# Gathering the tokens of eight experts of 48 places at a time in place of four of 64, in a two-layer trunk with a mixture of experts

## The edit

The gather is made for four pairs, eight experts, at once. CAP is 48, so one gather has 8 x 48 = 384 columns in `sel` and `xgT`, with one bank of PSUM for each of the eight blocks of features, three banks in turn; a layer has two gathers in place of four. A pair's products still read 64 columns from each expert's start (SEAT), of which the last 16 are the next expert's places; the choice matrix that puts rows back has zeros there. The loops of all engines go over four pairs. The next gather's `sel` is made in the first of four pairs. GpSimd's copy now waits until TensorE has done one more job of the mixer (J_XB). Of the first loads, norm1's gain is halved and its right half comes behind the second tile of x. The routers' weights, and some buffers, are laid out anew. The core of the diff:

```diff
-CAP = 64
+CAP = 48
+SEAT = 64
 PAIRS = NE // 2
-NPASS = T // CAP
+NPASS = -(-T // CAP)
+OCT = 4
+SPREAD = 8 * CAP
...
-        xgT = blk(12, 2).rearrange("p (c s) -> p c s", c=DC)
-        selw = blk(14, off=512, width=512).rearrange("p (t s) -> p t s", t=NT)
-        silu_g = blk(15, width=FF)
+        xg0 = 12 * BLK + NT * SPREAD + 2 * T
+        xgT = arena[:, xg0:xg0 + DC * SPREAD].rearrange("p (c s) -> p c s", c=DC)
+        behind_xgT = arena[:, xg0 + DC * SPREAD:xg0 + DC * SPREAD + SEAT - CAP]
+        selw = left(1, 2 * NT * P).rearrange("p (t s) -> p t s", t=NT)
         hTs, hs = left(0, FC * P), left(0, FF, FC * P)
+        silu_g = left(0, FF)
...
         def gather_bank(r):
 
-            return (slotp[0][:, 512:1024], slotp[0][:, 0:512], M0[:, 512:1024], slotp[0][:, 512:1024])[r]
+            return (slotp[0][:, 512:512 + SPREAD], slotp[0][:, 0:SPREAD], M0[:, 512:512 + SPREAD])[r % 3]
...
             sp.dma_start(cst[:, 0:NFIRST], const[:, 0:NFIRST]).then_inc(consts_in, 16)
             for t in range(NT):
                 sp.dma_start(xs[:, t, :], x_tiles[:, t, :]).then_inc(x_in[t], 16)
-                if t == 0:
-                    sp.dma_start(gain_b[:, :], gain1[0]).then_inc(gain1_in, 16)
+                cols = slice(t * 512, (t + 1) * 512)
+                sp.dma_start(gain_b[:, cols], gain1[0, :, cols]).then_inc((gain1_in, gain1_right)[t], 16)
...
-                    with sp.Fori(start + PAIRS, end, 2) as it:
-                        for c in range(QUAD):
+                    with sp.Fori(start + PAIRS, end, OCT) as it:
+                        for c in range(PER_OCT):
                             sp.wait_ge(half_used, 6 * it + max(c - RING + 1, 0) + USED_BASE)
                             settle(sp)
-                            couple(quad_slot(c), it // 2 % (PAIRS // 2) * 2 + c // 6, c % 6 // 2, c % 2)
+                            couple(oct_slot(c), it // OCT % (PAIRS // OCT) * OCT + c // 6, c % 6 // 2, c % 2)
...
-                keep_busy(3)
+                keep_busy(3 if l else 1)
...
-                def gather(quad, r):
-
-                    bank = gather_bank(r)
-                    if r == 3:
-                        pe.wait_ge(xg_sb, 4 * quad + 1)
-                    for c2 in range(2):
-                        cc = 2 * r + c2
-                        o = bank[:, c2 * 256:(c2 + 1) * 256]
-                        for t in range(NT):
-                            for k, part in enumerate((hn_hi, hn_lo)):
-                                last = mm(o, part[:, t, cc * P:(cc + 1) * P], sel[:, t, :],
-                                          start=t == k == 0, stop=t == NT - 1 and k == 1)
+                def gather_tile(r, t):
+
+                    for k, part in enumerate((hn_hi, hn_lo)):
+                        last = mm(gather_bank(r), part[:, t, r * P:(r + 1) * P], sel[:, t, :],
+                                  start=t == k == 0, stop=t == k == 1, skip_group_check=True)
+                    return last
+
+                def gather(octet, r):
+
+                    if r >= 3:
+                        pe.wait_ge(xg_sb, DC * octet + r - 2)
+                    for t in range(NT):
+                        last = gather_tile(r, t)
                     last.then_inc(xg_ps, 1)
...
                 pe.wait_ge(hot_first.sem, hot_first.at(l, 1))
                 for r in range(3):
                     gather_tile(r, 0)
-                pe.wait_ge(sel_hot, start // 2 + 1 + l)
+                pe.wait_ge(sel_hot, start // OCT + 1 + l)
                 for r in range(3):
-                    pe.wait_ge(hn_lo_ready.sem, hn_lo_ready.at(l, NT + r))
+                    pe.wait_ge(hn_lo_ready.sem, hn_lo_ready.at(l, NT + r // 2))
                     gather_tile(r, 1).then_inc(xg_ps, 1)
-                gather(start // 2, 3)
+                pe.wait_ge(hn_lo_ready.sem, hn_lo_ready.at(l, NT + 2))
+                for r in range(3, DC):
+                    gather(start // OCT, r)
 
                 def weights(c, q, it, late):
 
-                    slot = quad_slot(c) if late else q % RING
+                    slot = oct_slot(c) if late else q % RING
                     pe.wait_ge(loaded[slot], couple_loaded_late(l, it, c) if late else couple_loaded(l, start, q))
                     return slot_mem(l, slot).rearrange("p (e n) -> p e n", e=2)
 
-                def pair(it, odd, n=None, first=False):
-
-                    late = n is None
-                    it0 = it - odd if late else None
+                def pair(it, at4, n=None, first=False):
+
+                    late, odd = n is None, at4 % 2
+                    it0 = it - at4 if late else None
                     for stage in range(2):
                         for h in range(2):
                             idx = 2 * stage + h
-                            wv = weights(6 * odd + idx, None if late else 6 * n + idx, it0, late)
-                            if late and not odd and idx == 0:
+                            wv = weights(6 * at4 + idx, None if late else 6 * n + idx, it0, late)
+                            if late and at4 == 0 and idx == 0:
                                 pe.wait_ge(y_lo_ready, 3 * it + Y_BASE)
                             for cc in range(4 * h, 4 * h + 4):
                                 if stage == 0 and cc % 4 == 0:
-                                    pe.wait_ge(xg_sb, it // 2 * 4 + cc // 2 + 2)
+                                    pe.wait_ge(xg_sb, it // OCT * DC + cc + 4)
                                 for i in range(2):
-                                    at = (2 * odd + i) * CAP
-                                    last = mm(M0[i * CAP:(i + 1) * CAP, stage * FF:(stage + 1) * FF],
-                                              xgT[:, cc, at:at + CAP], wv[:, i, cc % 4 * FF:(cc % 4 + 1) * FF],
+                                    at = cc * SPREAD + (2 * at4 + i) * CAP
+                                    last = mm(M0[i * SEAT:(i + 1) * SEAT, stage * FF:(stage + 1) * FF],
+                                              arena[:, xg0 + at:xg0 + at + SEAT],
+                                              wv[:, i, cc % 4 * FF:(cc % 4 + 1) * FF],
                                               start=cc == 0, stop=cc == DC - 1)
...
-                for n in range(PAIRS - 2):
-                    if n % 2 == 0 and n:
-                        pe.wait_ge(sel_hot, (start + n) // 2 + 1 + l)
-                        for r in range(4):
-                            gather((start + n) // 2, r)
-                    pair(start + n, n % 2, n, first=n == 0)
-                    if n == PAIRS - 4:
...
+                for n in range(PAIRS - OCT):
+                    pair(start + n, n, n, first=n == 0)
+                    if n == 2:
                         pe.wait_ge(pairs_known, l + 1)
                         settle(pe)
                         end = pe.value_load(pairs_end[0:1, 0:1], min_val=PAIRS * (l + 1), max_val=DEPTH * NPASS * PAIRS)
-                with pe.Fori(start + PAIRS - 2, end, 2) as it:
-                    pe.wait_ge(sel_hot, it // 2 + 1 + l)
-                    for r in range(4):
-                        gather(it // 2, r)
-                    pair(it, 0)
-                    pair(it + 1, 1)
+                with pe.Fori(start + PAIRS - OCT, end, OCT) as it:
+                    pe.wait_ge(sel_hot, it // OCT + 1 + l)
+                    for r in range(DC):
+                        gather(it // OCT, r)
+                    for at4 in range(OCT):
+                        pair(it + at4, at4)
                 last_mix(end, end // 2)
...
                 for t in range(NT):
                     pool.wait_ge(hT_lo_half.sem, hT_lo_half.at(l, t + 1))
                     pool.wait_ge(taken[t].sem, taken[t].at(l, 1))
+                pool.wait_ge(job_done.sem, job_done.at(l, J_XB + 1))
                 for own, time, ready in ((hT_hi, tT_hi, parity_hi), (hT_lo, tT_lo, parity_lo)):
...
                     cols = slice(half * 512, (half + 1) * 512)
+                    if l == t == 0 and half == 1:
+                        dve.wait_ge(gain1_right, 16)
...
-                hot = sel[:, :, :].rearrange("p t (e s) -> p t e s", e=4)
+                hot = sel[:, :, :].rearrange("p t (e s) -> p t e s", e=8)
 
                 def choose(e, base):
                     v.tensor_tensor(hot, c("iota")[:, bass.ds(base, CAP)].unsqueeze(1).unsqueeze(1)
-                                    .broadcast_to((P, NT, 4, CAP)),
-                                    rank2[:, bass.ds(e, 4), :].rearrange("p e t -> p t e").unsqueeze(3)
-                                    .broadcast_to((P, NT, 4, CAP)), ALU.is_equal).then_inc(sel_hot, 1)
-
-                def weigh(it, e):
-                    dve.wait_ge(sel_hot, it // 2 + 1 + l)
-                    v.tensor_tensor(selw.rearrange("p t (e s) -> p t e s", e=4), hot,
+                                    .broadcast_to((P, NT, 8, CAP)),
```

(186 more changed lines are left out.)

14 lines of the change are left out of this document (6 added, 8 removed).

## What the kernel has to compute

```python
D_MODEL = 1024; SEQ = 256; DEPTH = 2; N_EXPERTS = 16; N_GROUPS = 4; TOP_K = 2; EXPERT_FF = 512
...
def moe_ffn(h, router_w, router_b, w_gate, w_up, w_down):
...
    gmask = jnp.any(gsel[..., None] == jnp.arange(N_GROUPS), axis=-2)
    emask = jnp.repeat(gmask, EXPERTS_PER_GROUP, axis=-1)
    topw, topi = lax.top_k(jnp.where(emask, scores, -jnp.inf), TOP_K)
...
    def expert_rows(args):
        xb, e = args
        return (jax.nn.silu(xb @ w_gate[e]) * (xb @ w_up[e])) @ w_down[e]
...
def reference(x, positions, norm1_gain, w_in, ...):
    for l in range(DEPTH):
        h = rmsnorm(x, norm1_gain[l])
        x = x + mixer_block(h, positions, w_in[l], ...)
        h = rmsnorm(x, norm2_gain[l])
        x = x + moe_ffn(h, router_w, router_b, w_gate[l], w_up[l], w_down[l])
    return x
```

## The kernel as it stood

| what | before |
|---|---|
| time, median of 3 runs (lowest to highest) | 1096.16 us (1095.97 to 1096.69) |
| profiled execution: time, and span of the core | 1096.19 us, 1094.4 us |
| TensorE matmuls busy | 1075.6 us (98%) |
| VectorE, ScalarE, GpSimd busy | 574.5 us (52%), 469.4 us (43%), 13.5 us (1%) |
| moved | 313.67 MB, mean 287 GB/s |
| TensorE's granted clock, mean | 0.999 of full speed |
| chain that ended last | PE 94%, DVE 3%, ACT 1%, issue 1%, DMA 1% |

### Profiler output for the unedited kernel

The page is one execution under the profiler, slowest core; times in us unless marked ns, Lnnn a source line. Parts: engine busy times, 40 slices in busy tenths (PEclk is TensorE's granted clock), DMA queues, the critical chain, the costliest instruction groups (busy, mean ns, idle before and its releaser), DMA issues.

```text
span 1094.4 us, 14420 instructions
## 1 busy us (share of the span) xinstructions
PE 1075.6 (98%) x5828; PEld 745.8 (68%) x5828; DVE 574.5 (52%) x915; ACT 469.4 (43%) x766; POOL 13.5 (1%) x9
## 2 busy tenths in 40 slices
PE   7999999999999999999989999999999999999998
PEld 6998888888876344434479988888888853434433
DVE  7669774556565123223286687745575642323222
ACT  5677565566543001001266856655655521010101
POOL 2000000000000000000020000000000000000000
PEclk9999999999999999999999999999999999999999
DMA  9544544253796999999964354452449979999995
GB/s 372 218 154 174 199 166 154 77 231 154 305 427 268 431 429 428 426 428 429 422 238 184 128 220 154 154 190 80 191 159 378 393 307 430 425 428 428 429 426 229
DMA packets 24531, 313.67 MB, mean 287 GB/s; under 512 B 3216, under 2 KB 3344, under 8 KB 6032
## 3 DMA queue, kind: packets, MB, share of 16 engines
q1 hardware_dynamic: 24192, 312.74, 70.2%
q10 hardware_dynamic: 272, 0.00, 0.0%
HBM read 311.68 MB, written 1.05 MB: 286 GB/s over the span
## 4 chain that ended last, share of the span: by engine, by line
PE 94%; DVE 3%; ACT 1%; issue 1%; DMA 1%; SPq 0%; DVEq 0%; ACTq 0%
PE slot L724 36%; PE M L1092 20%; PE slot L1124 10%; PE slot L707 8%; PE slot L950 3%; PE slot L1019 2%; PE slot L1042 1%; PE M L907 1%; PE M L884 1%; PE M L1042 1%; PE slot L647 1%; PE slot L974 1%; PE M L858 1%; PE slot L1111 1%; PE M L897 1%
## 5 line engine op out<-in xcount | busy, mean ns | idle before, releaser
L1569 DVE TENSOR_TENSOR w_lo<-ring,w_hi 128x1024 fp32r<-128x1024 f32 x198 | 239.6, 1231 | 143.0 <-ACT w_hi L1185 142.5
L1185 ACT ACTIVATE w_hi<-ring 128x1024 fp32r<-128x1024 f32 x200 | 207.5, 1053 | 97.9 <-PE slot L724 67.7
L724 PE MATMUL slot<-w_hi,hT_hi 128*128 128x512 f32 x480 | 191.3, 399 | 0.0
L724 PE MATMUL slot<-w_lo,hT_hi 128*128 128x512 f32 x480 | 187.2, 390 | 0.0
L724 PE MATMUL slot<-w_hi,hT_lo 128*128 128x512 f32 x480 | 186.9, 389 | 0.0
L2025 DVE TENSOR_TENSOR ring_down<-arena,M 128x512 f32<-128x512 f32 x16 | 11.0, 687 | 200.1 <-PE M L1092 200.1
L724 PEld LDWEIGHTS slot<-w_lo,hT_hi 128*128 128x128 f32 x480 | 90.1, 188 | 19.5
L724 PEld LDWEIGHTS slot<-w_hi,hT_hi 128*128 128x128 f32 x480 | 90.2, 188 | 18.3 <-issue 0.8
L724 PEld LDWEIGHTS slot<-w_hi,hT_lo 128*128 128x128 f32 x480 | 90.3, 188 | 18.0 <-issue 0.5
L1092 PE MATMUL M<-arena 128*64 128x512 f32 x352 | 78.1, 593 | 0.0
L707 PE MATMUL slot<-tT_hi,w_hi 128*128 128x256 f32 x256 | 73.4, 287 | 1.7 <-DVE w_lo L1569 1.7
(11 more groups left out here) (334 smaller groups left out, 1671.4 us busy)
## 6 DMA issues: line engine op xcount, KB each, us to landing
ring<-in_w_mix SPq DMA_DIRECT2D x48, 2048.0 KB, 7.8
arena<-in_w_gate SPq DMA_DIRECT2D x12, 2048.0 KB, 19.4
ring<-in_w_down SPq DMA_DIRECT2D x12, 2048.0 KB, 21.7
arena<-in_w_up SPq DMA_DIRECT2D x10, 2048.0 KB, 19.0
ring<-in_w_gate SPq DMA_DIRECT2D x10, 2048.0 KB, 19.8
arena<-in_w_down SPq DMA_DIRECT2D x8, 2048.0 KB, 17.8
ring<-in_w_up SPq DMA_DIRECT2D x8, 2048.0 KB, 20.5
ring_params<-in_w_gate SPq DMA_DIRECT2D x4, 2048.0 KB, 19.1
```

The lines of the kernel that those rows point to most:

```text
L724: last = mm(o[:, t * 512:(t + 1) * 512], h[:, 2 * n + cc, t * P:(t + 1) * P], w[:, cc * 512:(cc + 1) * 512], start=n == cc == k == 0, stop ...
L1185: A(piece_of(w_hi, i), source(l, i), ACT.Copy).then_inc(hi_ready.sem, 1)
L1569: v.tensor_tensor(piece_of(w_lo, i), source(l, i), piece_of(w_hi, i), ALU.subtract)\
```

## A guess before measuring

The prediction took TensorE to bound the expert stage, narrowly ahead of weight transfers. From 1096.2 us it took 4.9 for two layers' gathers and 1.3 for copy and first loads, giving 1090.0 us, range 1086.5 to 1095.0.

## Measured

New time over old: 1.0088, so slower.

The changed kernel takes 1105.71 us (1105.58 to 1106.27), the kernel before 1096.07 us on the same chip: ratio 1.0088, 95% interval 1.0078 to 1.0098. It is slower by 9.6 us where 6.1 us less were forecast. Its profiled execution took 1105.82 us.

The account below looks back on a forecast made before the run.

Parts of the forecast that it names:

- the gather saves TensorE 3.8 us a layer: Expert stage: 128 gather products of 256 columns, 15.4 us a layer, become 64 of 384 columns, 11.5 us.
- the first gather delays the first gate product, and with it the transfers, by 1.9 us: Start of each layer's experts: first gather grows from 3.8 to 5.8 us, so weight queues restart and finish 1.9 us later.
- the transfers are 4.35 us ahead at the end, so that 2.4 us a layer remain: End of layer 2: transfers stream to about 1079.6 us, last weights used at 1083.95; minus 1.9 us delay, 2.4 us saved.
- GpSimd's later copy brings 1 us: Copy slows VectorE's splits; moving it may remove TensorE's 1.7 us wait in layer 2, counted as 1 us for possible collisions.
- the first loads bring 0.3 us: Start of the kernel: the changed first loads were counted as a gain of 0.3 us.
- The strongest way named for a slower end, a second pass at 1326 us: Experts: over 48 tokens for any expert forces a second pass of eight pairs, 236 us of transfers; slower overall had 0.09.

## Afterwards

### Why the prediction was wrong

**The main cause of the 9.6 us stands in no term of the sum: the arena's growth moved hT.** The prediction costed the gather, GpSimd's copy and the first loads, and put nothing down for the mixer's 1,632 products that load their weights from hT, the transposed activations; no line of theirs is edited. But hT is allocated behind the arena, the kernel's large working buffer, which grew by 1,088 bytes a partition, and so its distance to these products' moving operand w_hi changed; the products then start 233.3 ns apart and not 227.5, which is 9.5 us for all of them. With hT allocated ahead of the arena, and all else of the change kept, the kernel took 1095.95 us in place of 1105.71, and the products started 227.2 ns apart. With hT and what else lies behind the arena moved by 64 bytes in the kernel before, that one took 1104.01 us in place of 1096; with all large buffers moved by 64 bytes, their distances kept, it took 1096.03. Both directions are shown. Which distances are slow, and what in the memory or in TensorE makes them so, is open.

**That the gather saves TensorE 3.8 us a layer** was nearly right: 256 columns cost 0.120 us before, 384 cost 0.176 after (estimated: 0.18), which makes 128 x 0.120 - 64 x 0.176 = 4.1 us. How much of it is the buffers' places is open: with the normalized tokens hn 64 bytes further from the 0/1 matrix sel, 256 columns cost 0.114 us in the kernel before.

**That the first gather delays the first gate product, and with it the transfers, by 1.9 us** was right in kind. From the rank products to the first gate product it is 5.34 us before and 7.52 after in layer 1, 5.28 and 7.54 in layer 2: 2.2 and 2.3 us. The last weights of layer 2 then landed 194.0 us after the first gate product, as against 193.9 before, so the whole delay reached them.

**That the transfers are 4.35 us ahead at the end, so that 2.4 us a layer remain,** was mis-sized. The lead was counted from 1079.6 us, as if a share of 0.29 in the window from 1079 to 1081 were 0.58 us of traffic that then ends. The share is a mean over 16 engines that finish one after another: at 1080 to 1080.5 us 33 GB/s were still moved, and the weights counted as landed at 1081.2, so the lead was 2.8 us. Less the 2.3 us of delay, 0.5 us were to be had in layer 2. Measured from the router's rank products, which stand ahead of the gather, to TensorE's last product it is 0.3 us there and, up to the next layer's transposes, 0.0 in layer 1 (0.5 and 0.3 with hT put ahead). TensorE waits for weights now, as forecast, 1.2 us twice and 0.5 us once near the end; the transfers take back what the gather saves.

**That GpSimd's later copy brings 1 us** had the wrong sign. The 1.7 us wait beside the copy in layer 2 left its place, but a wait of 1.4 us came at the new place in both layers, as VectorE's operations beside the copy take 2.6 us in place of 0.7. With the copy put back alone, the median was 0.6 us lower in each of two pairs of runs, one with hT behind the arena and one with it ahead. The forecast had counted a wait that goes, and not looked at what VectorE does at the place where the copy goes.

**That the first loads bring 0.3 us** is not told apart. The mixer's first products that load their weights from w_hi begin at 26.63 us and not at 26.85, but in two kernels that keep the old loads they began at 26.75 and 26.98, and no run changes the loads alone.

**The strongest way named for a slower end, a second pass at 1326 us,** didn't come: eight pairs a layer run, as before. The way that came was not named.

### What to carry to other kernels

When a diff grows a buffer, list what is allocated behind it and which operand pairs change their distance; a group of matmuls with the same source line, shape and count but a longer mean is the sign. Put buffers whose size is still being tuned behind those that feed the longest streams of matmuls. Where transfers run at full share beside a busy engine, take the lead from the time at which a transfer lands and not from a window's mean share, and ask what the change does to the moment at which the queue starts.

### What the runs showed of the hardware

Where a matmul's weights lie against its moving operand is worth 2.5% of its time, with no wait to be seen in the profile. Products of 512 columns with weights of 128 columns started 227 ns apart with 131,072 or 49,152 bytes from w_hi to hT, and 232 to 233 ns apart with 131,136, 132,160 or 132,224. (w_hi is the high part of the mixer's weights, the moving operand here, and hT the transposed activations, whose low part lies 8,192 bytes behind the high one.) Moving both operands, with all other large buffers, by 64 bytes changed nothing. The rule behind it isn't settled: the two fast distances are whole numbers of 16 KB, the slow ones aren't, and for the gather's products of 256 columns it was the other way round, 120 ns at exactly 8,192 bytes from sel to hn and 114 at 8,256.

The Trainium skill, page "TensorE: Matmul & The Clock Gate", section "Part 2: What happens when you issue a matmul", says that loading the next tile's weights doesn't steal SBUF read bandwidth from the running matmul. These runs show that the place from which the weights are loaded still counts: it made a stream of matmuls 5.8 ns slower each. Whether read bandwidth is what they lose is not shown.
